# Interleaving two thirds of the adaLN modulation blocks into the prefix pass, with weight slots from a free list

**Profiler page.** One profiled execution on the slowest core, in us unless ns is written; L12 is line 12 of the kernel. 1 busy time (PEld: TensorE's weight loads), 2 busy tenths in 40 slices (PEclk: granted clock), 3 DMA queues, 4 the chain that ended last, 5 costly groups with the idle time before them and its releaser, 6 DMA issues.

```text
span 6759.2 us, 85327 instructions; the slowest of 8 cores (6699.2 to 6759.2 us)
## 1 busy us (share of the span) xinstructions
PE 3820.6 (57%) x29252; PEld 3001.3 (44%) x29252; DVE 2001.8 (30%) x6019; ACT 1936.5 (29%) x4489; POOL 514.8 (8%) x753
## 2 busy tenths in 40 slices
PE   1114676763554534557645556685555696555687
PEld 1102444542443424436534445574444485444476
DVE  0012333332323336523023332313333212443220
ACT  0024344342333324311013332103333112433211
POOL 1110110100110100001100000010000010000010
PEclk9999787876776755578867667796777797777788
DMA  9990789995899956636942223462222384222365
GB/s 143 135 133 31 109 101 115 120 118 75 132 144 132 151 97 178 181 112 216 211 122 101 100 88 131 163 242 109 98 88 88 112 288 157 99 88 94 131 224 181
DMA packets 575606, 902.03 MB, mean 133 GB/s; under 512 B 51207, under 2 KB 481415, under 8 KB 497927
## 3 DMA queue, kind: packets, MB, share of 16 engines
q0 software_dynamic: 478416, 776.13, 52.7%
q1 hardware_dynamic: 96766, 120.45, 5.8%
HBM read 1024.13 MB, written 187.62 MB: 179 GB/s over the span
## 4 chain that ended last, share of the span: by engine, by line
PE 36%; DVE 18%; ACT 16%; DMA 16%; issue 11%; another core or an unknown queue 1%; DVEq 1%; ACTq 0%; SPq 0%; POOL 0%; POOLq 0%
PE psb L250 35%; ACT sb_RA L263 6%; DMA sb_w<-w_ada 6%; ACT L263 5%; DVE sb_RA L272 5%; DVE sb_RA L276 4%; DMA sb_RA<-shg 2%; DMA sb_w<-w_down 2%; ACT sb_junk L263 2%; PE psb L253 2%; DMA sb_w<-wcache 1%; DVE sb_junkf L276 1%; ACT sb_RA L282 1%; DMA wcache<-w_up 1%
## 5 line engine op out<-in xcount | busy, mean ns | idle before, releaser
L250 PE MATMUL psb<-sb_hT,sb_w 128*128 128x256 bf16 (+2 forms) x7424 | 783.7, 265 | 261.8 <-DMA sb_w<-wcache 72.8
L263 ACT ACT_TABLE_LOAD x500 | 641.5, 1283 | 891.0 <-PE psb L250 437.0
L250 PEld LDWEIGHTS psb<-sb_hT,sb_w 128*128 128x128 bf16 x7424 | 658.8, 100 | 377.0 <-issue 273.3
L293 POOL DMA_DIRECT2D sb_w<-wcache x556 | 297.6, 535 | 5067.3 <-PE psb L250 3452.0
L250 PE MATMUL psb<-sb_w,sb_hT 128*128 128x256 bf16 x5120 | 649.1, 291 | 34.6 <-ACT sb_RA L282 17.4
L250 PEld LDWEIGHTS psb<-sb_w,sb_hT 128*128 128x128 bf16 x5120 | 530.6, 105 | 137.4 <-issue 46.7
L250 PE MATMUL psb<-sb_RA,sb_w 128*128 128x256 bf16 (+1 forms) x4096 | 488.6, 283 | 75.4 <-DMA sb_w<-w_down 69.9
L253 PE MATMUL psb<-sb_identb,sb_RA 128*128 128x128 bf16 x896 | 138.1, 278 | 628.7 <-DVE sb_RA L272 251.8
L250 PEld LDWEIGHTS psb<-sb_RA,sb_w 128*128 128x128 bf16 x4096 | 412.2, 101 | 151.4 <-issue 81.2
L272 DVE TENSOR_TENSOR sb_RA<-sb_RA 128x256 bf16<-128x256 f32 (+4 forms) x648 | 278.8, 446 | 411.2 <-ACT sb_RA L263 382.1
L250 PE MATMUL psb<-sb_RA 128*128 128x128 bf16 (+2 forms) x1088 | 183.4, 278 | 352.3 <-DVE sb_RA L272 256.5
(11 more groups left out here) (184 smaller groups left out, 5111.6 us busy)
## 6 DMA issues: line engine op xcount, KB each, us to landing
sb_w<-wcache POOLq DMA_DIRECT2D x556, 1024.0 KB, 6.3
sb_w<-w_ada POOLq DMA_DIRECT2D x48, 1024.0 KB, 30.2
wcache<-w_in POOLq DMA_DIRECT2D x45, 1024.0 KB, 35.2
wcache<-w_up POOLq DMA_DIRECT2D x32, 1024.0 KB, 46.8
wcache<-sb_w SPq DMA_DIRECT2D x20, 1024.0 KB, 10.0
wcache<-w_out POOLq DMA_DIRECT2D x16, 1024.0 KB, 43.0
wcache<-w_down POOLq DMA_DIRECT2D x16, 1024.0 KB, 35.2
hgs<-sb_RA SPq DMA_DIRECT2D x16, 1024.0 KB, 7.1
```

The costliest lines, as they stand in the source:

```text
L250: S.op("pe", lambda e: e.matmul(out, lhsT, rhs, start=start, stop=stop), R, W)
L263: S.op("act", lambda e: e.activation(out, in_, func, **kw), R, W)
L293: S.op(eng, lambda e: e.dma_start(out=out, in_=in_), R, W, dma=chan)
```

**Timings so far.**

| | before |
|---|---|
| median of 2 runs | 6911.63 us (6864.69 to 6958.58) |
| the profiled execution: time / span of its slowest core | 6760.76 us / 6759.2 us |
| PE, DVE, ACT, POOL busy share of the span | 57%, 30%, 29%, 8% |
| DMA packets in all | 575606, 902.03 MB |
| share of the 16 DMA engines' span, GpSimd's queue | 52.7% |
| share of the chain that ended last: PE, DVE, ACT, DMA, issue | 36%, 18%, 16%, 16%, 11% |

**Computes.**

```python
mod = jnp.einsum('bd,de->be', jax.nn.silu(c), w_ada) + b_ada          # (b, 6 * 2048)
sh1, sc1, gt1, sh2, sc2, gt2 = jnp.split(mod[:, None, :], N_MOD, axis=-1)

h = _rms(x) * g_pre_mix * (1 + sc1) + sh1
proj = jnp.einsum('btd,de->bte', h, w_in)                              # 2048 -> 14368
...                                                                    # HGRN2 and SSD recurrences
mix = jnp.einsum('bte,ed->btd', jnp.concatenate([o_a, o_b], axis=-1), w_out)
x = x + gt1 * (_rms(mix) * g_post_mix)

h = _rms(x) * g_pre_mlp * (1 + sc2) + sh2
m = jnp.einsum('btf,fd->btd', jnp.square(jax.nn.relu(jnp.einsum('btd,df->btf', h, w_up))), w_down)
x = x + gt2 * (_rms(m) * g_post_mlp)
```

**Change tried.** The first 16 blocks (`sh1`, `sc1`) stay in front. The other 32 move into the loop of the prefix pass, one at every twelfth step; what is left of them runs behind the loop. The vectors derived from them are computed after the pass, with a barrier of their own. `modT` moves from the scratch region `RA`, which the prefix pass uses, into `oT`. The four weight slots are taken from a free list rather than by request number modulo four, because a slot can now be held across requests that come and go.

```diff
             def _pump(self, upto):
-                while self.issued < min(len(self.reqs), upto):
+                while self.issued < min(len(self.reqs), upto) and self.free:
                     j = self.issued
-                    if j >= NW and (j - NW) not in self.released:
-                        break
+                    self.slot_of[j] = self.free.pop(0)
                     self._issue(j)
                     self.issued += 1
...
+            def take(self, wd, r0=0, segs=None, hold=False):
...
+                for j in self.auto:
+                    self.free.append(self.slot_of[j])
+                self.auto = []
+                self._pump(i + NW)
+                assert self.issued > i, ("no free weight slot", i)
+                if hold:
+                    self.held[id(wslots[self.slot_of[i]])] = i
+                else:
+                    self.auto.append(i)
...
             def release(self, slot):
...
-                self.released.add(self.held.pop(id(slot)))
+                self.free.append(self.slot_of[self.held.pop(id(slot))])
                 self._pump(self.taken + NW - 1)
...
-        for cbk in range(6 * D // WB):
+        def ada_block(cbk):
             wsl = W.take(w_ada_d, 0, [(cbk * WB, WB)])
...
+        NADA = 6 * D // WB
+        NADA1 = 2 * D // WB
+        for cbk in range(NADA1):
+            ada_block(cbk)
...
+        def gada():
+            for cbk in range(NADA1, NADA):
+                ada_block(cbk)
+                yield
+
+        def ada_finish():
+            derive_G(G2, 4, "g2")
...
+            S.barrier()
...
             stepc = 0
+            ga = gada()
             for u_ in range(8):
...
                         if stepc % 6 == 0:
                             W.preconvert()
+                        if stepc % 12 == 0:
+                            next(ga, None)
+            for _ in ga:
+                pass
             S.barrier()
...
             prefix_pass()
...
+        ada_finish()
```

More of the change, by code:

```diff
@@ L404, in __init__ @@
                 self.nconv = 0
+                self.free = list(range(NW))
+                self.slot_of = {}
                 if reqs is None:
@@ L425, in _issue @@
                 k = self.keys[i]
-                slot = wslots[i % NW]
-                chan = "w%d" % (i % NW)
+                slot = wslots[self.slot_of[i]]
+                chan = "w%d" % self.slot_of[i]
                 if k in self.cached:
@@ L438, in _issue @@
                     ci = self.cidx[k]
-                    DMA("sp", "wb%d" % (i % NW), self.cache_d[ci], slot[:].rearrange("p a b -> p (a b)"), [slot], [(self.cbuf, ci)])
+                    DMA("sp", "wb%d" % self.slot_of[i], self.cache_d[ci], slot[:].rearrange("p a b -> p (a b)"), [slot], [(self.cbuf, ci)])
                     self.cached.add(k)
             def _pump(self, upto):
-                while self.issued < min(len(self.reqs), upto):
+                while self.issued < min(len(self.reqs), upto) and self.free:
                     j = self.issued
-                    if j >= NW and (j - NW) not in self.released:
-                        break
+                    self.slot_of[j] = self.free.pop(0)
                     self._issue(j)
                     self.issued += 1
+            def take(self, wd, r0=0, segs=None, hold=False):
+                i = self.taken
+                if self.record is not None:
+                    self.record.append((wd.tensor.name, r0, tuple(segs)))
+                    self.taken += 1
+                    return wslots[i % NW]
+                assert i < len(self.reqs), "weight stream exhausted"
+                assert self.reqs[i][0] is wd and self.reqs[i][1] == r0 and tuple(self.reqs[i][2]) == tuple(segs), \
+                    ("weight stream order mismatch", i, self.reqs[i][1:], r0, segs)
+                for j in self.auto:
[7 more added lines that the diff above has]
+                    self.auto.append(i)
+                self.taken += 1
+                return wslots[self.slot_of[i]]
             def preconvert(self):
@@ L471, in preconvert @@
                 self.cached.add(k)
[L473 to L492, removed]
             def release(self, slot):
@@ L508, in build @@
         oT = sb("oT", [128, 32, NC_], BF16, nparts=32)
+        modT = Buf("modT", oT[:].rearrange("p a b -> p (a b)")[:, 0:96 * (NS + 1) * 2].bitcast(F32)
+                   .rearrange("p (a b) -> p a b", a=96), 96)
         mixT = Buf("mixT", XM[:, NKC * NC_:2 * NKC * NC_].rearrange("p (a b) -> p a b", a=NKC), NKC)
@@ L515, in build @@
         RA = st.enter_context(nc.sbuf_tensor("sb_RA", [128, RA_BYTES // 2], BF16))
-        modT = Buf("modT", RA[:, 0:96 * (NS + 1) * 2].bitcast(F32).rearrange("p (a b) -> p a b", a=96), 1)
         SH1b = sb("SH1b", [128, NKC, NS + 1]); SH2b = sb("SH2b", [128, NKC, NS + 1])
@@ L540, in build @@
                        start=(kc == 0), stop=(kc == NKC - 1))
-                ACT(modT[:, ch, :], pq[:, 0:NS + 1], AF.Identity, [pq, colv], [modT], bias=col("bada", ch, 1))
+                ACT(modT[:, ch, :], pq[:, 0:NS + 1], AF.Identity, [pq, colv], [(modT, ch)], bias=col("bada", ch, 1))
+        NADA = 6 * D // WB
+        NADA1 = 2 * D // WB
+        for cbk in range(NADA1):
+            ada_block(cbk)
         G1 = sb("G1", [128, NKC, NS + 1]); G2 = sb("G2", [128, NKC, NS + 1])
@@ L546, in bc3, with derive_G @@
             return ap2.unsqueeze(2).to_broadcast([128, NKC, NS + 1])
-        for (Gx, sci, gname) in ((G1, 1, "g1"), (G2, 4, "g2")):
+        def derive_G(Gx, sci, gname):
             TS("dve", Gx[:], modT[:, sci * 16:(sci + 1) * 16, :], 1.0, None, ALU.add, None, [modT], [Gx])
             TTo("dve", Gx[:], Gx[:], bc3(col(gname)), ALU.mult, [Gx, colv], [Gx])
-        for (Gx, gti, gname) in ((GT1, 2, "gp1"), (GT2, 5, "gp2")):
-            TTo("dve", Gx[:], modT[:, gti * 16:(gti + 1) * 16, :], bc3(col(gname)), ALU.mult, [modT, colv], [Gx])
+        derive_G(G1, 1, "g1")
         CP("act", SH1b[:], modT[:, 0:16, :], [modT], [SH1b])
-        CP("act", SH2b[:], modT[:, 48:64, :], [modT], [SH2b])
         SH1 = SH1b
         SH2 = SH2b
-        TAP("modT", modT[:], [modT])
-        S.barrier()
+        def gada():
[4 more added lines that the diff above has]
+            derive_G(G2, 4, "g2")
+            for (Gx, gti, gname) in ((GT1, 2, "gp1"), (GT2, 5, "gp2")):
+                TTo("dve", Gx[:], modT[:, gti * 16:(gti + 1) * 16, :], bc3(col(gname)), ALU.mult, [modT, colv], [Gx])
+            CP("act", SH2b[:], modT[:, 48:64, :], [modT], [SH2b])
+            TAP("modT", modT[:], [modT])
+            S.barrier()
         junk = sb("junk", [128, 512], BF16)
@@ L1409, in build @@
             prefix_pass()
+        else:
+            for _ in gada():
+                pass
+        ada_finish()
         if npre:
```

**Estimate beforehand.** The prediction took the modulation stage to be bound by its weight transfers. It summed 262 - 36 - 31 - 30 = 165 us saved, 2.4%, and forecast 6745 us, range 6600 to 6900 us.

**Effect.** The kernel now needs 1.1% less time.

The changed kernel takes 0.989 of the time before, 95% interval 0.9845 to 0.9935: 1.1% less, about 75 us. The medians over all runs are 6810.65 us (27 runs) against 6907.61 us (26 runs). The profiled executions have spans of 6691.6 us and 6759.2 us, 67.6 us apart.

A forecast was written before the change was run, and what follows sets the result against it.

The forecast's parts named there:

- the front: Modulation stage ahead of the prefix loop: moving 32 of its 48 blocks takes 262 us off, all on the path.
- the matmuls: 1024 moved modulation matmuls on PE in the prefix loop: at most 62 us, half of it counted, 31 us.
- The room on the DMA engines: Prefix loop: room of 266 us up to a DMA share of 1.18, against 309 needed, costing some 36 us.
- The uneven arrival of weights: Prefix loop: weights arriving unevenly, together with the late vectors and their barrier, cost another 30 us.
- strongest way to the other side: Prefix loop: one block prefetched behind conversions, 20 us exposed 32 times, adding 640 us; 0.10 for slower by over 2%.

**Why the prediction was right on the direction and wrong on the size.**

The prediction was 165 us saved, as 262 us off the front less 36 us for the DMA engines, 31 us for the matmuls and 30 us for weights that arrive unevenly. The measured ratio of 0.989 is about 75 us saved.

**The main cause.** The loop of the prefix pass grew by 202 us, from 981 to 1184 us (mean of eight cores, first to last w_in matmul), and so gave back most of what the front gained. 157 us of that are TensorE waiting for weights, where it waited for none before, nearly all of them (150 us) for blocks of w_in that had always been there. Two parts make it up. With a moved block's slot given back right behind its matmuls, rather than at the next request, the loop took 1110 us; with the moved blocks loading 1/16 of their rows 1086 us; with both 1017 us. So late requests cost 69 to 74 us of loop, the bytes of the moved loads 93 to 98 us, and 36 us of growth remain, of which 16 us are still waits for weights. With the w_in loads alone issued from the sync engine's queue, the same slots and the same bytes, the wait for w_in fell from 150 to 11 us, the loop took 1093 us and the kernel 0.973 of the time before. So these loads were late because of what stood ahead of them in GpSimd's queue: conversions, and waits for the slots of other loads. The queue had stopped for conversions before the change too, 347 us in the loop of one core without any wait of TensorE for weights; what the change took away is the lead of the requests, from about 30 of the loop's steps to 6 or 8.

**The front was right.** 262 us were to go; the loop's first matmul starts 256 us earlier (599.9 to 343.5 us, mean of the cores).

**The room on the DMA engines was the step that failed first.** It took the share of 1.18 of the first stage as what the whole loop could reach, which made 266 us of room and left 36 us over. Measured, the bytes of the moved loads cost 93 to 98 us of loop. Over the whole loop no kernel here had a share above 1.02, even while TensorE stood waiting for weights; that the loop would hold 1.18 was never shown. Nor is it shown why it did not: stretches of 50 us in the same loop reach 1.24. The share of 0.9 that the loop was said to have already was a reading of two stretches; over its whole loop that core stands at 0.81, the eight cores at 0.69 to 0.82. With 0.81 the same sum would have found more room than the moved loads need and no cost at all.

**The uneven arrival of weights was the second.** 30 us were allowed for it together with the late vectors. Giving the slots back at once took 69 to 74 us off the loop, and 16 us of waits stayed with the bytes gone as well. The changed kernel is not at the limit of its DMA engines: their share is 0.87 to 0.89 while TensorE waits 157 us, against 1.00 to 1.02 with the slots given back at once, since GpSimd's queue stands still in turn for slots and for conversions. The prediction had named this very mechanism as its strongest way to the other side, one block prefetched behind conversions on one queue, but priced it at 20 us for each of 32 moved blocks, 640 us. It struck another place: not the moved blocks but w_in blocks, in about one long stall per unit of the loop, up to 33 us each on TensorE.

**The matmuls cost no more than was said.** 31 us were counted. The 1024 matmuls are 32.4 us of busy TensorE. In the kernel that gives the slots back at once and loads 1/16 of the rows, which keeps all of them, the loop without its 16 us of waits is 1001 us, 20 us above the kernel before, so they and all else that came with the move cost 20 us; how much of that is the matmuls is not shown.

That the 6810.65 us lie within 6600 to 6900 us is no merit of the sum: the range also held almost no saving, and three terms of 97 us in all stand against 202 us of growth.

The sum as measured is 256 us off the front, less 202 us of loop, plus 9 us of a shorter drain at the barrier (37 to 28 us), 63 us at the start of the next stage; the spans of the two profiles differ by 67.6 us.

On queues, the Trainium skill says in "DMA: Bandwidth & Descriptors", section "Issuing engines are not separate DMA queues", that DMAs of the scalar, sync and gpsimd engines run on the same 16 DMA engines, and that starting them on several saves only the time to initiate them, "which is usually small relative to the DMA itself". Here more was saved: with the same bytes, 29 loads moved to the sync engine's queue took the loop from 1184 to 1093 us. In GpSimd's queue a transfer that waited for an earlier one held back all that stood behind it, for 31 us in the stop that was looked at.

**What to carry to other kernels.**

Before work is put into a stretch "with room", ask what its loads will stand behind: an in-order queue shared by prefetches, conversions and loads with waits of their own turns a late slot into a stall of loads that the change never touched. Count how many steps ahead each load is requested before and after, above all where slots are shared, and give a slot back where its last reader is, not at the next request. Do not take the share of the DMA engines that one stage reached as what another will hold over its whole length: here the first stage stood at 1.15 to 1.22 and the loop, in any order that was tried, at 1.02 or less.

**What the runs showed of the hardware.**

With loads of w_ada almost alone the share of the DMA engines was 1.15 to 1.22 over stretches of 100 us. As a mean over the loop, with conversions from DRAM to DRAM beside the loads, it was 0.99 to 1.02 in three kernels of different order, though single stretches of 50 us reached 1.24. Whether the mix or the stops of the queues hold the mean down was not tried.

The 1 MB cached loads landed after 21.0 us from GpSimd's queue and after 14.2 us from the sync engine's, beside the same transfers; the w_ada loads left on GpSimd's queue then took 38.2 us instead of 18.3.

The granted clock of the loop, a mean of stretches at 2.4 GHz (1.00) and at 1.2 GHz (0.50), went along with the stalls: 0.78 to 0.79 before, 0.73 to 0.75 with 157 us of waits for weights, 0.78 with 16 us of them. Between the two profiles the mean w_in matmul went from 321 to 332 ns and from 404 to 413 ns.
